# Expert weights in an MoE loop: gate and up weights of a side in one 2 MB transfer instead of two of 1 MB, table values read a step ahead, gate rows fetched one per step

## The edit

The values of the expert table are read by `look` two steps ahead, between the issues of gate and up weights and those of down weights; gate and up weights of a side come in one transfer each, issued when both halves have been used; the gate rows are issued one per step in steps 3 to 10. TensorE's first half of gate or up waits for the whole transfer, its second half for nothing new.

```diff
--- before.py
+++ after.py
@@ -1164,29 +1164,30 @@
             sp.dma_start(gate_p, grow[0:1].to_broadcast([P, D])).then_inc(m_grow, 16)
             sp.wait_ge(m_route, ROUTE_TAB)
 
-            now = None
+            def look(j):
+
+                return ([part_expert(j, i) for i in range(2)],
+                        [sp.value_load(eint[:, 1, NST * i + j:NST * i + j + 1], min_val=0, max_val=1) for i in range(2)])
+
+            now, then = None, look(1)
             for j in range(NST + 1):
-                then = None
                 if j + 1 < NST:
-                    then = ([part_expert(j + 1, i) for i in range(2)],
-                            [sp.value_load(eint[:, 1, NST * i + j + 1:NST * i + j + 2], min_val=0, max_val=1) for i in range(2)])
                     for at, used, done in ((0, e_g, e_wg), (4096, e_u, e_wu)):
-                        for q in range(2):
-                            sp.wait_ge(used, 2 * j + q + 1)
-                            for i in range(2):
-                                a = at + 2048 * q
-                                sp.dma_start(wset[i][:, a:a + 2048], then[0][i][:, a:a + 2048], cond=(then[1][i] > 0)).then_inc(done[q], 16)
+                        sp.wait_ge(used, 2 * j + 2)
+                        for i in range(2):
+                            sp.dma_start(wset[i][:, at:at + 4096], then[0][i][:, at:at + 4096], cond=(then[1][i] > 0)).then_inc(done[0], 16)
+                if 3 <= j < 3 + NSEQ:
+                    b = j - 3
+                    sp.wait_ge(m_grow, 32 + 16 * b)
+                    sp.dma_start(gate_s[SLEN * b:SLEN * (b + 1)], grow[b + 1:b + 2].to_broadcast([SLEN, D])).then_inc(m_grow, 16)
+                after = look(j + 2) if j + 2 < NST else None
                 if 1 <= j < NST:
                     for q in range(2):
                         sp.wait_ge(e_d, 2 * (j - 1) + q + 1)
                         for i in range(2):
                             a = 8192 + 2048 * q
                             sp.dma_start(wset[i][:, a:a + 2048], now[0][i][:, a:a + 2048], cond=(now[1][i] > 0)).then_inc(e_wd[q], 16)
-                if j == 2:
-                    sp.wait_ge(m_grow, 32)
-                    for b in range(NSEQ):
-                        sp.dma_start(gate_s[SLEN * b:SLEN * (b + 1)], grow[b + 1:b + 2].to_broadcast([SLEN, D])).then_inc(m_grow, 16)
-                now = then
+                now, then = then, after
             for s, c in enumerate(CHUNKS):
                 sp.wait_ge(f_e, s + 1)
                 sp.wait_ge(f_w, s + 1)
@@ -1802,7 +1803,7 @@
                 x = xT[j // 2 % 2]
                 for w, ready, s in ((0, e_wg, e_g), (1, e_wu, e_u)):
                     for q in range(2):
-                        pe.wait_ge(ready[q], 32 * (j + 1) + 16)
+                        pe.wait_ge(ready[q], 48 if q else 32 * (j + 1) + 16)
                         for k in range(4 * q, 4 * q + 4):
                             for i in range(2):
                                 for h in range(2):
```

## The computation

```python
def _grouped_moe(h, router_w, router_bias, w_gate, w_up, w_down):
    ...
    def expert_block(args):
        xb, e = args
        return (jax.nn.silu(xb @ w_gate[e]) * (xb @ w_up[e])) @ w_down[e]
    yb = lax.map(expert_block, (buf.reshape(n_blocks, MOE_BLOCK, D), block_expert))...
    return jnp.zeros_like(h).at[t_s].add(yb[pos] * w_s[:, None].astype(h.dtype))

x = x + g_m * mix
h = _rmsnorm(x, P['norm_moe_w']) * (1.0 + sc_f) + sh_f
x = x + g_f * _grouped_moe(h, ...)
```

## The kernel as it stood

| what | value |
|---|---|
| time, median of 3 | 2521.79 us (2516.52 to 2528.66) |
| span of the profiled execution | 2525.1 us |
| TensorE busy (PE) | 2357.3 us, 93% |
| DMA queue q1 (weights among others) | 280.57 MB, its packets 30.4% of 16 engines' span |
| expert loop, first to last gate or up matmul | 1906.0 to 2462.1 us |
| PE share of the chain that ended last | 73%; DMA 9%, 7% of it into the arena from in_moe |

### Its profile

One profiled execution on the slowest core, in us unless ns is written; L12 is line 12 of the kernel. 1 busy time (PEld: TensorE's weight loads), 2 busy tenths in 40 slices (PEclk: granted clock), 3 DMA queues, 4 the chain that ended last, 5 costly groups with the idle time before them and its releaser, 6 DMA issues.

```text
span 2525.1 us, 42315 instructions
## 1 busy us (share of the span) xinstructions
PE 2357.3 (93%) x16568; PEld 1600.7 (63%) x16568; DVE 1281.4 (51%) x2068; ACT 817.1 (32%) x1598; POOL 897.2 (36%) x816
## 2 busy tenths in 40 slices
PE   5999999999999999999899999999988899889994
PEld 3555787777777777776677767775464444444443
DVE  5337566666336566786959936984361011101115
ACT  3132222222222233326277632221242222222224
POOL 0001443443666556766955445761000000000003
PEclk9999999999999999999999999999998999999997
DMA  8231111112212212511201244333046546856436
GB/s 333 85 149 67 46 55 51 53 56 88 91 51 73 67 46 81 179 72 36 87 29 45 88 155 161 119 124 120 1 190 249 206 171 261 325 229 264 148 134 234
DMA packets 83546, 316.84 MB, mean 125 GB/s; under 512 B 10444, under 2 KB 37652, under 8 KB 59540
## 3 DMA queue, kind: packets, MB, share of 16 engines
q1 hardware_dynamic: 71252, 280.57, 30.4%
q0 software_dynamic: 8928, 22.03, 2.5%
q10 hardware_dynamic: 3168, 11.54, 1.1%
HBM read 711.76 MB, written 63.71 MB: 307 GB/s over the span
## 4 chain that ended last, share of the span: by engine, by line
PE 73%; DMA 9%; DVE 8%; ACT 4%; issue 3%; POOL 2%; SPq 1%; DVEq 0%; ACTq 0%; POOLq 0%
PE psum L836 24%; PE psum L1810 9%; PE psum L724 9%; PE psum L612 8%; DMA arena<-in_moe 7%; PE psum L1794 5%; PE psum L1665 5%; PE psum L1392 2%; DMA arena<-in_ada 1%; ACT arena L2140 1%; PE psum L1280 1%; PE psum L1779 1%; PE psum L1254 1%; PE psum L636 1%; PE psum L1607 1%
## 5 line engine op out<-in xcount | busy, mean ns | idle before, releaser
L836 PE MATMUL psum<-arena 128*128 128x288 f32 x3360 | 863.0, 410 | 19.9 <-POOL arena L2326 6.6
L836 PEld LDWEIGHTS psum<-arena 128*128 128x128 f32 x3360 | 622.9, 191 | 202.0 <-issue 19.9
L1810 PE MATMUL psum<-arena 128*32 128x256 f32 x5632 | 327.1, 388 | 37.2 <-DMA arena<-in_moe 36.0
L1810 PEld LDWEIGHTS psum<-arena 128*32 128x32 f32 x5632 | 179.8, 112 | 169.9 <-DMA arena<-in_moe 40.8
L724 PE MATMUL psum<-arena 128*128 128x288 f32 x896 | 217.4, 406 | 0.0
L612 PE MATMUL psum<-arena 128*128 128x384 f32 x624 | 206.0, 489 | 2.9 <-issue 2.9
L724 PEld LDWEIGHTS psum<-arena 128*128 128x128 f32 x896 | 170.2, 190 | 47.2
L2456 POOL DMA_INDIRECT y_raw<-arena,small x22 | 23.5, 1068 | 494.3 <-PE psum L1779 422.9
L2339 POOL TENSOR_TENSOR arena<-arena,cst 128x288 f32<-128x288 f32 (+1 forms) x204 | 180.4, 887 | 30.2 <-ACT arena L930 9.8
L2259 ACT ACTIVATE arena<-psum 32x512 f32<-32x512 f32 x174 | 102.4, 589 | 233.2 <-PE psum L1794 231.7
L612 PEld LDWEIGHTS psum<-arena 128*128 128x128 f32 x624 | 117.1, 190 | 88.3 <-issue 10.4
(11 more groups left out here) (610 smaller groups left out, 3400.7 us busy)
## 6 DMA issues: line engine op xcount, KB each, us to landing
arena<-in_moe SPq DMA_DIRECT2D x532, 1024.0 KB
arena<-in_gate SPq DMA_DIRECT2D x28, 1024.0 KB, 5.2
arena<-in_ada SPq DMA_DIRECT2D x12, 2048.0 KB, 9.9
gate_raw<-arena SPq DMA_DIRECT2D x128, 144.0 KB, 1.8
arena<-gate_raw SPq DMA_DIRECT2D x32, 576.0 KB, 4.0
y_rows<-arena ACTq DMA_DIRECT2D x22, 512.0 KB
arena<-in_br SPq DMA_DIRECT2D x8, 1024.0 KB, 6.4
y_save<-arena SPq DMA_DIRECT2D x3, 2304.0 KB, 9.2
```

Of the source, the lines that this page charges most:

```text
L836: last = nc.tensor.matmul(bank(6 + i % 2)[:, 0:NQ4], w[:, k, :], x[:, k, :], start=(k == 0), stop=(k == 3))
L1810: last = nc.tensor.matmul(bank(w)[o:o + 32, 0:256], x[:, a:a + 32], wset[i][:, 4096 * w + 512 * k + 256 * h:4096 * w + 512 * k + 256 * (h ...
```

## Timing with the edit

The kernel now needs 1.2% more time.

| | before | after |
|---|---|---|
| time, median of 4 | 2522.73 us (2516.52 to 2528.66) | 2554.35 us (2552.66 to 2557.04) |
| ratio, 95% interval | | 1.0117 (1.010 to 1.0134) |
| span of the profiled execution | 2525.1 us | 2555.2 us |
| ahead of the first gate matmul | 1906.0 us | 1911.9 us |
| hidden-row transposes of step 0 to those of step 43 | 550.3 us | 574.8 us |

A forecast was written before the change was run, and what follows sets the result against it. TensorE sets the pace, except in steps whose expert changes, where the weight stream does. Lost overlap 12 + later start 3 - gate rows 4 - larger transfers 1 = 10 us slower: 2532 us, range 2512 to 2550 us.

The forecast's parts named there:

- the spread gate rows: Eight gate-row issues, 3.58 us in one piece ahead of a changed step's weights: spreading them returns 3 to 4 us.
- The later issue: Gate transfer in steps whose expert changes: starts 0.7 us later, costing 3 us in all over some of them.
- a backlog ends the wait: Up weights in a changed step: last half starts about 18 us after first issue, so backlog, not its late issue, decides.
- The lost overlap: Up matmuls in changed steps: 64 instead of 32 left after the last bytes, 1.9 us in six or seven steps, about 12 us.
- waits of about 12 us for down weights: One step after an up wait, in three or four of about ten cases: they absorb the lost overlap.
- Larger transfers: Gate and up weight transfers: fewer, larger ones may save a little more, say 1 us.
- the rival of the prediction: Larger transfers stream 10% faster in ten changed steps: 18 us back, about 2515 us; faster by over 0.5% had chance 0.17.
- The schedule: Around the expert loop: spread gate rows return 3 to 4 us; the earlier table reads give no more back.

The follow-up runs named there:

- halves, early issue, fine wait: Changed kernel without merged transfers: each 1 MB half issued as soon as free, TensorE waits for each half by itself; 2519.92 us, ratio 0.9995 to before.
- changed, longer filler: Changed kernel plus extra matmuls on constants ahead of its longest weight waits, twice as long as meant; 2554.57 us, ratio 1.0131.
- changed, fitting filler: Changed kernel plus about half as much filling with matmuls on constants, 24 to 96 records a wait; 2544.70 us, ratio 1.0092.
- halves, early issue, coarse wait: Against the new schedule with 1 MB halves issued as each is free: TensorE's first half waits for both halves; 2543.65 us, ratio 1.0083.
- halves, late issue, fine wait: Against the new schedule with 1 MB halves: both issued only when both have been used, TensorE waits for each by itself; 2540.39 us, ratio 1.0071.
- halves, late issue, coarse wait: Changed kernel in all but transfer size: 1 MB halves issued only when both are used, TensorE waits for both; 2565.87 us, ratio 1.0171.

## Review

### Why the prediction was right in direction and three times too small

The main cause: merging the two halves took away the overlap on both sides of a transfer whose stream was already the limit. In the steps of the expert loop that need a new expert's weights the stream started later, and TensorE, once it had the last bytes, had twice the work left, part of it at the lower clock. Four kernels with the schedule of the change but 1 MB transfers show it. With the halves issued late the kernel took 2540.4 us (ratio to before 1.0071), with the halves issued early but TensorE waiting for both 2543.7 us (1.0083), with both of these 2565.9 us (1.0171), and with neither 2519.9 us (0.9995). The late issue is worth 20.5 us, the wait for both 23.7 us, and together they measured 45.9 us. The changed kernel, which differs from the one with both only by one 2 MB transfer in place of two of 1 MB, has 1.0117, about 14 us less; that leaves the 31.6 us, as 45.9 - 14 - 0.3 = 31.6.

- **Direction and mechanism.** The prediction said that merging costs the overlap of up matmuls with the last transfer and a later start, and that the spread gate rows give 3 to 4 us back. The runs show both losses; of the gain the trace shows 3.0 us in the one step behind the eight gate-row issues, and the medians nothing. It forecast 10 us more, 2532 us in a range up to 2550 us; measured were 2554.35 us. Even its direction was held loosely: slower by over 0.5% had a chance of 0.40, within 0.5% one of 0.43.
- **The later issue was put at 0.7 us in some steps, 3 us in all. This is the step that failed most, a term sized at a seventh:** with the early and the late issue side by side it is 20.5 us. The first gate issue, 3.4 us behind the transposes that bound a step in the kernel before, comes at 4.4 us after the change, and would come at 2.6 to 2.7 us with the earlier table reads alone, so merging delays it by 1.7 us. The first half of up is delayed by as much (6.1 to 7.8 us). The prediction had itself found that a backlog ends the wait, but didn't draw the conclusion: the time from the first issue to the last landing stayed within about 1 us of itself for 1 MB transfers (16.2 to 17.0 us in step 14). So the shift was paid in nearly every changed step, not some: 0.9 to 3.6 us in eleven of 14.
- **The lost overlap was put at 1.9 us in six or seven steps, 12 us.** The wait alone cost 23.7 us. First, the count of steps was too low: with TensorE waiting for both halves and nothing else changed, eleven steps grew, by 1.7 to 5.7 us. The prediction let waits of about 12 us for down weights absorb the loss in three or four; those 12 us are the time of a transfer on the chain, while TensorE itself idled for down weights 1.83 and 0.60 us in the step whose rows it read. Second, the merged wait is one long idle stretch instead of short ones, and the prediction had no term for the clock: in step 14, behind 3.45 us of idleness, the granted clock was 0.71, and 64 matmuls took 5.35 instead of 3.66 us. With matmuls on constants in eight such waits the clock held, the matmuls behind them took 3.66 us, and the ratio fell from 1.0117 and 1.0113 to 1.0092, 5 to 6 us, a size that its interval (1.0073 to 1.0111) does not fix well.
- **Larger transfers were put at 1 us; they gave about 14 us.** This was the rival of the prediction, named with 18 us, and it did happen: from the first issue to the last landing, with the same 5.3 MB moved and the same late issue, one step took 15.3 us with 2 MB transfers and 17.1 us with 1 MB ones. It was real and lost against two costs that were each larger. The Trainium skill, "DMA: Bandwidth & Descriptors", section "Measured (HBM→SBUF, 128 partitions, SWDGE, issued from GpSimd)", has 341 GB/s at 1 MB and 425 GB/s at 16 MB. The trace agrees in direction, with 312 GB/s for 1 MB and 346 GB/s for 2 MB transfers over that stretch, for another kind of queue.
- **The schedule was put at 3 to 4 us of gain.** As a whole the kernel with only the new schedule was 0.3 us faster, ratio 0.9981 to 1.0009: not to be told from nothing. An issue of the first gate half 0.7 us earlier bought no earlier last landing in three late steps with a change (steps 31, 34 and 39: 17.1, 19.4 and 17.1 us behind the transposes of the step before, against 17.5, 19.4 and 17.1 us).

What stays open: why 0.7 us of earlier issue gave nothing in the medians while 1.7 us of later issue cost 20.5 us; and the code ahead of the loop, which is the same in all kernels, took 5.9 us more in the profiled changed kernel. See the last section.

### What to carry to other kernels

Two halves of a transfer pay at both ends: the first can start while its consumer still works on the second, and the consumer can start on the first while the second streams. Where the stream is the limit, count the later start in full for nearly every transfer that is needed soon, and all the consumer's remaining work behind the last byte, before fewer issues or larger transfers are counted as a gain. A wait of 2 to 4 us in one piece can cost TensorE more than its length: here 1.7 us more behind 3.45 us, and nothing behind some others.

### What the runs showed of the hardware

- The lower clock came behind short waits too: 64 matmuls took 5.35 us instead of 3.66 us after idle stretches of 2.08 us (step 28) and 2.43 us (step 4) in the repeated run of the changed kernel. It did not come behind every long one: in the first trace of the same kernel they took 3.66 us after 2.62 us (step 28) and 3.39 us (step 10). The size differed too: in step 34 5.35 us after 3.82 us of idleness in one execution, 6.49 us after 4.24 us in the other.
- The stretch from 1000 to 1200 us is the same code in all kernels, 700 us ahead of the loop. Its granted clock was 1.00 before and 0.97 after. Here before, and then after:

```profile
1000.00:1200.00 200.00, 193.43 (x845) 145.43 (x843) 153.00 (x217) 79.83 (x136) 135.67 (x125) 1.00 0.26 91
```

```profile
1000.00:1200.00 200.00, 193.29 (x827) 144.77 (x826) 147.48 (x215) 74.59 (x130) 129.90 (x122) 0.97 0.26 90
```

In all kernels, one profiled execution each:

| kernel | clock, 1000 to 1200 us | first gate matmul of the loop | idle ahead of gate and up matmuls |
|---|---|---|---|
| before | 1.00 | 1906.0 us | 37.2 us |
| halves, early issue, fine wait | 1.00 | 1904.1 us | 27.5 us |
| changed, longer filler | 1.00 | 1907.0 us | 23.2 us |
| changed, fitting filler | 0.98 | 1907.6 us | 29.0 us |
| halves, early issue, coarse wait | 0.98 | 1908.9 us | 49.5 us |
| halves, late issue, fine wait | 0.97 | 1910.9 us | 41.7 us |
| changed | 0.97 | 1911.9 us | 54.3 us |
| changed, repeated | 0.97 | 1911.7 us | 53.3 us |
| halves, late issue, coarse wait | 0.97 | 1913.4 us | 63.4 us |

The kernels whose loop idles more tend to have the lower clock ahead of it and start the loop later, though not in strict order. No run here explains how a stretch could depend on what comes behind it, and chance is not excluded with so few traces. It is 5.9 of the 30.1 us between the spans before and after, so a part of the 20.5 and 23.7 us may lie ahead of the loop as well.
